# An eight-core decoder layer: the transposes of Q stand one projection group later in TensorE's order

## What was changed

The items of Q get a lag of 8.7 instead of 7.0 in the order of plan, so `tr` and `cp` of Q come 1.7 later, and so do `S`, `ex`, `mk`, `U`, `ut` (and `ob`, `ob_tr`, `ob_cp`), whose times hang on it. `sq`, `ab`, `ln`, `add` and `sc` stay where they were, and so does everything of K. The last item of Q keeps 7.0. No instruction is added or taken away, and no buffer changes.

```diff
 LAG = 7.0
+LAG_Q = 8.7
 ...
                     if own:
                         st["nq"] = n
                         e = at + 5.4
+                        lag = LAG if q == 3 * NT - 1 else LAG_Q
                         ev += [(at + 3.6, "zq", m)]
-                        ev += self.item(n, e)
+                        ev += self.item(n, e, lag)
                         n += 1
-                        s = e + LAG + 1.6
+                        s = e + lag + 1.6
                         ev += [(s, "S", q), (s + 0.5, "ex", q), (s + (4.5 if g else 3.4), "U", q), (s + (5.1 if g else 4.0), "ut", q)]
 ...
     @staticmethod
-    def item(n, e):
+    def item(n, e, lag=LAG):
         return [(e + 0.1, "sq", n), (e - 4.5, "tb", n), (e + 0.7, "ab", n), (e + 2.0, "ln", n), (e + 2.9, "add", n),
-                (e + 4.4, "sc", n), (e + LAG, "tr", n), (e + LAG + 0.4, "cp", n)]
+                (e + 4.4, "sc", n), (e + lag, "tr", n), (e + lag + 0.4, "cp", n)]
```

## What the kernel has to compute

```python
aq = rmsnorm(aq, q_gain); ak = rmsnorm(ak, k_gain)      # per head of 128
aq = rotate(aq, rope_freq); ak = rotate(ak, rope_freq)
for g, (window, dilation) in enumerate(((128, 1), (512, 4), (2048, 16))):
    # query t attends to t, t-d, ..., t-window: own block of 128 keys and the block before it
    s = einsum('brnqhd,brnkhd->brnhqk', qs, kb) * hd ** -0.5
    e = exp(where(valid, s, -inf) - m);  o = einsum(e / sum(e), vb)
o = sum over g of softmax(lse)[g] * o_g                  # merged by the denominators
```

## The kernel as it stood

| | before |
|---|---|
| time, median of 3 | 1574.75 us (1572.09 to 1772.38) |
| profiled execution: time / span | 1571.55 us / 1570.4 us |
| PE busy | 1473.5 us, 94% |
| DVE, ACT, POOL busy | 696.6, 660.4, 772.1 us |
| attention (340 to 780 us): PE, DVE, ACT, POOL busy of each 40 us | 35.5 to 38.0, 21.8 to 32.2, 25.0 to 28.6, 24.8 to 32.3 us |
| granted TensorE clock there | 0.96 in the first 40 us, then 1.00 |

### Profiler output for the unedited kernel

How to read it: one execution, slowest core, us unless ns; L and a number is a source line. 1 busy time by engine, 2 the same in 40 slices (tenths; PEclk the granted TensorE clock), 3 DMA queues, 4 the chain that set the end, 5 groups by cost and what they waited for, 6 DMA issues and landing times.

```text
span 1570.4 us, 28373 instructions; the slowest of 8 cores (1551.4 to 1570.4 us)
## 1 busy us (share of the span) xinstructions
PE 1473.5 (94%) x8160; PEld 753.5 (48%) x8160; DVE 696.6 (44%) x1172; ACT 660.4 (42%) x2144; POOL 772.1 (49%) x801
## 2 busy tenths in 40 slices
PE   4989999979999899999889999988999999999998
PEld 2445555546666555555434444433444444444443
DVE  3635566636565777777722333320320310411444
ACT  3835555557676666677622222222013012022322
POOL 3736666656666777866521221245125035045444
PEclk9999999989999999999989999999999999999999
DMA  7980111291111722466592214298320331201544
GB/s 182 209 185 24 39 51 52 48 158 52 46 48 47 150 90 74 121 126 134 105 156 81 53 36 87 52 147 137 55 52 3 54 54 15 40 14 20 121 121 116
DMA packets 132453, 131.68 MB, mean 84 GB/s; under 512 B 52432, under 2 KB 111696, under 8 KB 132304
## 3 DMA queue, kind: packets, MB, share of 16 engines
q0 software_dynamic: 45808, 48.93, 20.9%
q1 hardware_dynamic: 86496, 80.94, 18.9%
HBM read 150.19 MB, written 19.14 MB: 108 GB/s over the span
## 4 chain that ended last, share of the span: by engine, by line
PE 77%; DMA 8%; DVE 5%; issue 4%; ACT 3%; POOL 2%; DVEq 0%; SPq 0%; ACTq 0%; POOLq 0%
PE pz L746 45%; PE ps L746 22%; PE pt L751 3%; PE po L746 2%; DMA sb_wb<-w_in 2%; DMA sb_actT<-sb_xnE 2%; DVE sb_tB L1377 1%; ACT sb_tB L1188 1%; DVE sb_qkf L1403 1%; DMA sb_xt<-x_own 1%; DMA sb_rtb<-rtabs 1%; DMA sb_oTg<-scr_o 1%; PE ps L947 1%; POOL sb_kf L1570 1%; PE po L967 1%
## 5 line engine op out<-in xcount | busy, mean ns | idle before, releaser
L746 PE MATMUL pz<-sb_wb,sb_hT_own 128*128 128x512 bf16 x1664 | 392.9, 381 | 0.1
L1542 POOL TENSOR_TENSOR sb_aT<-sb_rl 128x512 bf16<-128x512 f32 x128 | 133.4, 1045 | 245.1 <-ACT sb_rl L1102 245.0
L746 PEld LDWEIGHTS pz<-sb_wb,sb_hT_own 128*128 128x128 bf16 x1664 | 176.6, 113 | 137.3 <-issue 2.6
L746 PE MATMUL pz<-sb_actT,sb_wu 128*128 128x512 bf16 x1024 | 224.1, 381 | 6.6 <-ACT sb_rl L1102 4.6
L746 PE MATMUL ps<-sb_wdn,sb_aT 128*128 128x512 bf16 x1024 | 223.9, 379 | 2.0 <-DVE sb_x_t L1472 2.0
L1102 ACT ACTIVATE sb_rl<-pz 128x512 f32<-128x512 f32 x128 | 76.4, 597 | 320.3 <-PE pz L746 308.4
L1653 POOL TENSOR_TENSOR sb_tA<-sb_tA,sb_tB 128x512 f32<-128x512 f32 x85 | 127.5, 1500 | 101.0 <-DVE sb_tB L1377 98.4
L746 PEld LDWEIGHTS pz<-sb_actT,sb_wu 128*128 128x128 bf16 x1024 | 100.6, 98 | 129.4 <-issue 10.3
L1472 DVE TENSOR_TENSOR sb_x_t<-ps,sb_x_t 128x512 f32<-128x512 f32 x64 | 44.0, 691 | 265.9 <-PE ps L746 265.9
L746 PEld LDWEIGHTS ps<-sb_wdn,sb_aT 128*128 128x128 bf16 x1024 | 100.1, 98 | 123.1 <-issue 2.5
L746 PE MATMUL pz<-sb_wb,sb_hT_pre 128*128 128x512 bf16 x464 | 116.4, 396 | 26.6 <-DVE sb_rtB L1299 12.4
(11 more groups left out here) (197 smaller groups left out, 2270.1 us busy)
## 6 DMA issues: line engine op xcount, KB each, us to landing
sb_wb<-w_in POOLq DMA_DIRECT2D x15, 1024.0 KB, 20.9
sb_tab<-atabs SPq DMA_DIRECT2D x69, 128.0 KB, 2.7
scr_att<-sb_ut SPq DMA_DIRECT2D x32, 264.0 KB, 2.1
sb_xt<-x_pre SPq DMA_DIRECT2D x16, 512.0 KB, 8.6
sb_xt<-x_own SPq DMA_DIRECT2D x16, 512.0 KB, 4.1
sb_wu<-w_up POOLq DMA_DIRECT2D x8, 1024.0 KB, 12.6
sb_wdn<-w_down POOLq DMA_DIRECT2D x8, 1024.0 KB, 17.0
y<-sb_ot SPq DMA_DIRECT2D x16, 512.0 KB, 3.0
```

The costliest lines, as they stand in the source:

```text
L746: ins = pe.matmul(out, l, r, start=(i == 0), stop=(i == n - 1))
L1542: pool.tensor_tensor(out=k.aT[:, j, tg * 512:(tg + 1) * 512], in0=k.rl1[u % 2][:], in1=k.rl1[u % 2][:], op=ALU.mult).then_inc(k.e_aT, 1)
```

## Measured

Change in run time: +2.3%.

| | before | after |
|---|---|---|
| time, median | 1574.75 us | 1610.81 us |
| profiled execution: span of the slowest core | 1570.4 us | 1609.7 us |
| spans of the eight cores, mean | 1560.4 us | 1600.0 us |
| PE busy | 1473.5 us, 94% | 1466.6 us, 91% |
| DVE, ACT, POOL busy | 696.6, 660.4, 772.1 us | 714.9, 659.5, 775.0 us |

The kernel became slower: the ratio is 1.023, with a 95% interval of 1.0214 to 1.0245. Single executions of either kernel that took far longer (up to 1772 us before, 1658 us after) are left out of that ratio. TensorE's granted clock is no part of it: the means of the cores are 0.987 to 0.994 before and 0.987 to 0.992 after. The lower busy time of PE after says little: 158 of its 8,160 matmuls are missing from that trace.

What follows compares the result with a forecast made beforehand. TensorE was taken to bound the attention; net of what is won, dilations 16, 4 and 1 add 15 + 9 + 16 = 40 us, so 1614 us. It predicted 1612 us, range 1588 to 1630.

Steps and rivals of the forecast that it cites:

- The stops to be won: Attention: TensorE's waits for the scaled Q (23.5 us) and behind the copy of the merged output (6.5 us) go, -30 us.
- Dilation 16: Exponentials delay squares, rotary products and mask; TensorE stops 2.0 us instead of 0.9, about +15 us in 16 pairs of steps.
- Dilation 4: Only Q's projection is left between scores and product with V; a stop of 1.0 us instead of 0.5, +9 us.
- Dilation 1: Division falls ahead of Q's copy, which K's next transpose needs; loop about 9.0 us against a 7.9 us step, +16 us.
- The strongest way to the other side: If the engines' queues have more room than read, the waits simply vanish and the time is 1545 us.

## Looking back

### Why the prediction came out as it did

The kernel became slower by 2.3% (1610.81 against 1574.75 us), near the 1612 us that were forecast, but the sum was closer than its terms, and that is luck: two of them were too large and one too small.

**The main cause.** Moving Q's transposes also moved the scores, exponentials, masks and products with V, but not the squares, rotary products and scalings. Engines that work strictly in order thereby got long operations ahead of urgent ones, and TensorE stops for them three times over: in dilation 16 for a mask that stands behind Q's products, which wait for squares behind the exponentials; in dilation 4 for a mask with one projection, not two, to hide behind; in dilation 1 for the copy of Q, which stands behind the division. With the three orders mended and Q's transposes left late, the kernel took 1546.29 us, where the changed one takes 1610.81 and the one before 1574.75. With the transposes and copies of Q put back early and only the rest late, it still took 1603.69 us; the stop for the mask stayed in dilation 16, and in dilation 4 TensorE waited for the scaled Q instead, 15.5 us in 16 times (9.4 us in the kernel before). The Trainium skill, PSUM — Partial Sum Buffer, section Engine vs sequencer instructions, calls the queues of ScalarE, VectorE and GpSimd strictly first in, first out. By that rule, the trace agrees: the mask at 440.78 us began 2.4 us after its exponentials were done.

**The stops to be won: right in the main.** The forecast took 23.5 us of waits for the scaled Q and 6.5 us behind the copy of the merged output as removable. The first fell to 7.3 us and the second went. With all three orders mended the kernel is 29 us faster than the one before (1546.29 against 1575.26 us beside it): 13.6 us shorter in dilation 16 (171.7 to 158.1 us), 0.4 us in dilation 4 and 10.6 us in dilation 1. In dilation 16 that is the 13.9 us of waits for the scaled Q that the group had; in dilation 4 nothing was won; in dilation 1 the moved transposes of the merged output may have a part in it. No run has the mended orders with Q's transposes early, so how much of the gain is due to the late transposes is argued from the waits and not shown.

**Dilation 16: mechanism right, size too large.** The forecast said a stop of 2.0 us instead of 0.9, +15 us. Its own stops give more, 1.1 us in each of 16 pairs or 17.6 us. Measured were a stop of about 1.3 us in each pair and +8.7 us for the group (171.7 to 180.4 us). The term that was mis-sized is the chain from Q's projection to the product with V, taken as 6.4 us against 4.4 us of TensorE's work: by the trace it was 6.1 us (435.37 to 441.44 us), and TensorE had 4.7 us of work in it, the stop of 1.33 us taken off; the first half of the product, which needs only GpSimd's mask, ran ahead. With the exponentials put behind Q's squares the group took 157.2 us and the kernel 1589.93 us, so this was the cause there.

**Dilation 4: mechanism right, size too small.** The forecast said a stop of 1.0 us instead of 0.5, +9 us; the group grew by 15.9 us (122.8 to 138.7 us). The new stop itself was not undersized: the product with V waited for its masks for 13.6 us in 16 steps, 0.85 us in each. What failed is that the waits of the transposes were to go. They had been 8.3 us in this group, and 7.8 us stayed, 4.0 for the copy of Q and 3.8 for a scaled item. So TensorE's waits rose by 13.1 us, and its busy time by 2.8 us. With the product with V one projection later the group took 122.4 us and the kernel 1596.39 us, so the product's place was the cause there.

A part of that stop is probably the price of the mask and the scaling. In the new order they run right beside GpSimd's mask, tables and additions, and take 1.31 us (12 of the 16 masks) and 0.94 us on the average, where the kernel before has 0.74 and 0.73 us (510 to 655 us). The Trainium skill, SBUF — State Buffer, section SBUF: two separate sides, says that a VectorE operation with two SBUF inputs and a GpSimd operation that reads SBUF exclude each other for the whole instruction. By that rule, the trace agrees in the main: a scaling begun at 586.29 us took 1.12 us, 0.54 of them behind the end of GpSimd's mask at 586.87 us, where 0.68 us is its time alone. No run made these operations shorter, so their share of the stop is not shown; with the product one projection later the masks stayed as long and cost nothing that shows.

**Dilation 1: mechanism right, gain over before overstated.** The forecast said a loop of 9.0 us instead of 7.9 us, +16 us. By the trace one loop, from one transpose of K to the next, took 8.94 us (741.10 to 750.04 us), so the new loop was right; in the kernel before the same distance is 8.04 us (699.35 to 707.39 us), not 7.9. That makes 0.9 us and not 1.1 in each of 15 steps, 13.5 us, and the group grew by 12.6 us (125.1 to 137.7 us). The average step, with the other stops of the group in it, went from 8.3 to 9.2 us. The division that was named as the one in the way was: placed behind Q's copy, with the transpose and copy of the merged output later too, the group took 114.5 us and the kernel 1590.85 us; with Q's transpose and copy put back early and the division left in its place, the group took 121.0 us. The length of the division is not its arithmetic: with the multiplication left out and a plain copy in its place, that copy took 1.15 us as the median and 0.43 us at best, and the kernel did not get faster (1614.41 us, a group of 134.4 us).

**The sum.** 15 + 9 + 16 = 40 us were forecast, 8.7 + 15.9 + 12.6 = 37.2 us measured: errors of -6.3, +6.9 and -3.4 us that mostly cancel. The strongest way to the other side, 1545 us if the queues had room, did not happen in this order. The mended orders reached 1546 us, but not by the same sum: dilation 4 gave nothing, and dilation 1 gave more than its 6.5 us of waits.

### What to carry to other kernels

Where engines work through lists in a fixed order, moving an operation moves it past others on every engine that its dependants use. Before giving the matrix engine more distance ahead of one wait, write down for each engine what the moved work now stands ahead of and behind, and move what belongs together. Price operations of VectorE and GpSimd by how long they take in the neighbourhood that they will have, not by how long they take alone, and compare a step with the same step of the kernel before, over several of them.

### What the runs showed of the hardware

- VectorE's mask, a bf16 multiplication of 128x512, takes 0.41 us in the changed kernel's dilation 16 (440.78 us, GpSimd idle as it begins) and has a median of 1.48 us in dilation 4, where GpSimd works beside it, for the 12 masks of this row. The row gives shortest, median and longest in ns:

```profile
L1410 DVE TENSOR_TENSOR sb_E<-sb_E,sb_msk x12: 939/1484/1495, 558.2 to 688.6; 128x512 bf16<-128x512 bf16 x12
```

- A copy with a single SBUF input (128x512, float32 to bf16) is held up in the same way: 0.43 us at best, 1.15 us as the median beside an addition on GpSimd. Leaving out arithmetic there saved 0.26 us of 1.41.
- GpSimd pays as well: its table product of 128x256 took 1.18 us between VectorE's scaling and mask, where it took 0.73 us in dilation 16 (at 438.59 us), with VectorE idle beside it.
